# Which engine copies the turned attention weights out of PSUM

### Which function is being tuned?

```python
sc = jnp.einsum('bgrqd,bgkd->bgrqk', qi, k, preferred_element_type=jnp.float32)
p = jax.nn.softmax(sc, axis=-1).astype(v.dtype)
return jnp.einsum('bgrqk,bgkd->bgrqd', p, v)
```

### What does the change do?

In A, C, gq, both ca, both na and both df, ACT makes the copies of all jobs; 88 of them were DVE's. B, whose jobs have up to three copies each, keeps the alternation, and ml is as it was.

```diff
-        attA = Attention("A", jobs, probA, turnedA, A_HEADS, stA)
+        attA = Attention("A", jobs, probA, turnedA, A_HEADS, stA, all_act=True)
...
-        attC = Attention("C", jobs, probC, turnedC, C_HEADS, stC)
+        attC = Attention("C", jobs, probC, turnedC, C_HEADS, stC, all_act=True)
...
-        att_gq = Attention("gq", jobs, prob_gq, turned_gq, E_Q, st_gq)
+        att_gq = Attention("gq", jobs, prob_gq, turned_gq, E_Q, st_gq, all_act=True)
...
-                self.att = Attention(tag, jobs, prob, turned, CA_HEADS, self.st)
+                self.att = Attention(tag, jobs, prob, turned, CA_HEADS, self.st, all_act=True)
...
-            z.att = Attention(z.tag, jobs, z.prob, z.turned, H4, z.st)
+            z.att = Attention(z.tag, jobs, z.prob, z.turned, H4, z.st, all_act=True)
...
-            z.att = Attention(z.tag, jobs, z.prob, z.turned, 4, z.st)
+            z.att = Attention(z.tag, jobs, z.prob, z.turned, 4, z.st, all_act=True)
```

### What does the profiler show before the change?

How to read it: one execution, slowest core, us unless ns; L and a number is a source line. 1 busy time by engine, 2 the same in 40 slices (tenths; PEclk the granted TensorE clock), 3 DMA queues, 4 the chain that set the end, 5 groups by cost and what they waited for, 6 DMA issues and landing times.

```text
span 2546.3 us, 29041 instructions
## 1 busy us (share of the span) xinstructions
PE 2256.4 (89%) x11240; PEld 1820.6 (72%) x11240; DVE 1361.6 (53%) x2323; ACT 1050.7 (41%) x1658; POOL 176.0 (7%) x171
## 2 busy tenths in 40 slices
PE   7899788399884799979899999998997798999999
PEld 5788667355442688878678887877886687788877
DVE  1425363588775474475555553356557555555533
ACT  2324252277664344354443332244335444433322
POOL 2100100201102010210000001022000000000100
PEclk8799899599997899989999999999988999999999
DMA  7327411799997211102223332241110131233222
GB/s 234 117 93 169 108 67 38 295 337 376 380 382 258 65 38 34 67 17 100 67 66 99 99 96 86 99 141 40 57 50 1 67 100 54 79 99 100 99 87 79
DMA packets 137919, 308.23 MB, mean 121 GB/s; under 512 B 16643, under 2 KB 84227, under 8 KB 124815
## 3 DMA queue, kind: packets, MB, share of 16 engines
q1 hardware_dynamic: 118384, 242.32, 27.2%
q0 software_dynamic: 19392, 63.98, 8.3%
HBM read 275.25 MB, written 38.33 MB: 123 GB/s over the span
## 4 chain that ended last, share of the span: by engine, by line
PE 54%; DVE 8%; ACT 3%; issue 3%; DMA 0%; POOL 0%; DVEq 0%; POOLq 0%; ACTq 0%
PE bank L349 15%; PE bank L351 15%; PE bank L350 15%; PE bank L345 5%; PE bank L789 1%; PE bank L558 1%; ACT w_hi L512 1%; DVE prob_df L857 1%; DVE w_lo L422 0%; DVE prob_na L857 0%; ACT w_hi L417 0%; ACT prob_na L868 0%; DVE w_lo L519 0%; DMA y<-rows_out,dest 0%; DVE st_ca L874 0%
## 5 line engine op out<-in xcount | busy, mean ns | idle before, releaser
L422 DVE TENSOR_TENSOR w_lo<-raw,w_hi 128x2048 fp32r<-128x2048 f32 (+1 forms) x107 | 248.0, 2317 | 396.2 <-ACT w_hi L417 396.2
L417 ACT CAST w_hi<-raw 128x2048 fp32r<-128x2048 f32 (+1 forms) x107 | 202.7, 1894 | 413.5 <-PE bank L351 413.5
L349 PE MATMUL bank<-hT_hi,w_hi 128*128 128x512 f32 x888 | 349.1, 393 | 0.1
L350 PE MATMUL bank<-hT_lo,w_hi 128*128 128x512 f32 x888 | 348.0, 392 | 0.0
L351 PE MATMUL bank<-hT_hi,w_lo 128*128 128x512 f32 x888 | 348.0, 392 | 0.0
L349 PE MATMUL bank<-w_hi,hT_hi 128*128 128x512 f32 (+4 forms) x832 | 304.2, 366 | 11.3 <-DVE hT_lo L576 4.5
L350 PE MATMUL bank<-w_lo,hT_hi 128*128 128x512 f32 (+4 forms) x832 | 302.1, 363 | 0.0
L351 PE MATMUL bank<-w_hi,hT_lo 128*128 128x512 f32 (+4 forms) x832 | 301.7, 363 | 0.0
L349 PEld LDWEIGHTS bank<-hT_hi,w_hi 128*128 128x128 f32 x888 | 168.4, 190 | 36.7 <-issue 2.0
L350 PEld LDWEIGHTS bank<-hT_lo,w_hi 128*128 128x128 f32 x888 | 168.4, 190 | 35.2
L351 PEld LDWEIGHTS bank<-hT_hi,w_lo 128*128 128x128 f32 x888 | 168.1, 189 | 35.4
(11 more groups left out here) (602 smaller groups left out, 3810.3 us busy)
## 6 DMA issues: line engine op xcount, KB each, us to landing
gate_up<-in_w_experts SPq DMA_DIRECT2D x64, 1024.0 KB, 26.3
raw<-in_ffn_w_up SPq DMA_DIRECT2D x88, 512.0 KB, 4.5
down<-in_w_experts SPq DMA_DIRECT2D x32, 1024.0 KB, 27.7
raw<-in_ffn_w_down SPq DMA_DIRECT2D x22, 1024.0 KB, 4.8
rows_in<-qB POOLq DMA_DIRECT2D x1, 12032.0 KB, 65.0
raw<-in_ev_w_in SPq DMA_DIRECT2D x10, 1024.0 KB, 5.0
xg<-rows_in POOLq DMA_DIRECT2D x32, 256.0 KB, 8.7
rows_out<-yo POOLq DMA_DIRECT2D x32, 256.0 KB, 6.5
```

The lines of the kernel that those rows point to most:

```text
L349: pe.matmul(dst, w[0], m[0], start=start, stop=False)
L350: pe.matmul(dst, w[0], m[1], start=False, stop=False)
L417: a.copy(h.hi[:, 0:n], raws[i % N_RAW][:, 0:n]).then_inc(*SCALAR.up("w hi", i))
L422: v.tensor_tensor(h.lo[:, 0:n], raws[i % N_RAW][:, 0:n], h.hi[:, 0:n].bitcast(F32), ALU.subtract).then_inc(*VECTOR.up("w lo", i))
```

### How long did it take before?

| what | before |
| --- | --- |
| median of 3 runs | 2546.38 us (2539.43 to 2548.18) |
| profiled execution, its span | 2548.09 us, 2546.3 us |
| busy: PE / DVE / ACT | 2256.4 / 1361.6 / 1050.7 us |
| granted TensorE clock, mean | 0.94 |
| copy of 128x512 for df: DVE L842, ACT L818, mean | 689 ns, 575 ns |
| copy of 128x256 for ca: DVE L842, ACT L818, median | 415 ns, 372 ns |
| PE's waits for DVE's copies: A, C, gq, ca, na, df | 5.3, 5.3, 3.7, 9.9, 9.7, 16.8 us |
| DVE / ACT / PE busy, 1912 to 1951 us (df0) | 30.45 / 21.57 / 32.69 us |
| DVE / ACT / PE busy, 1962 to 2007 us (df1) | 32.27 / 23.58 / 32.32 us |
| DVE / ACT / PE busy, 941 to 1006 us (gq) | 37.89 / 35.13 / 61.27 us |

### What did the forecast say?

TensorE bounds the attentions' first halves, a ring of ACT and DVE their second. Exits 8, df0 4 and df1 2 make 14 us, less 1 or 2 for swallowed exits: 2534 us, between 2520 and 2546.

### Faster or slower?

New time over old: 0.9933, so faster.

The changed kernel took 2522.92 us, the median of 8 runs (2519.63 to 2524.67), against 2543.12 us before (8 runs, 2532.28 to 2548.18): 20.2 us or 0.8% less by the medians. The ratio of the comparison, 0.9933 with a 95% interval of 0.9917 to 0.9949, is not the quotient of these medians (0.9921); by it the gain is 17 us, between 13 and 21. The time lies inside the predicted range, near its lower end; the likeliest case had about 12 us of gain, from the 2546.4 us of the three runs then known.

A forecast was written before the change was run, and what follows sets the result against it.

The forecast's parts named there:

- the likeliest case: Whole kernel: 2534 us; chances: faster 0.68, within 0.3% 0.25, slower 0.07.
- TensorE's waits there were slack: Attentions: most of the 50.7 us TensorE waits for DVE's copies is slack; moving them only lets it wait elsewhere.
- the forecast's 14 us of gain: Attentions: exits 8 us, df0 4 us and df1 2 us, before taking off 1 or 2 for swallowed exits.
- the exits: Attentions: ACT's copy precedes the exp, product done sooner; about 1.5 us each in na0, na1, about 1 elsewhere: 8 us.
- A, C and gq with "about 1 us" each: Exits of A, C and gq: product done sooner, about 1 us each, within the 8 us for exits.
- df0 is paced by DVE: df0 from 1919 to 1943: DVE sets the pace, four copies stand in its chain, exit on top: 4 us.
- df1 and the cross attentions: df1: two copies on the chain, the last behind output work, 2 us; cross attentions: exits about 1 us each.
- The strongest way to slower: Cross and df steps: ACT with all copies queued runs exps late, half a microsecond in 16 steps: 2554 us; slower 0.07.

### Why was the prediction right, and where it was too small?

**The main cause.** TensorE no longer stands for a copy that DVE makes only after its next maximum. In the ring, the eight steps from an attention's middle on in which ACT and DVE also split the next stage's weights, TensorE waited 1.4 to 2.0 us for it in two or three of the four odd steps of A, C, gq, na and ca, and 0.2 to 0.6 us in a step after the change. It therefore came out of the ring one product behind, and often at the half clock of 1.2 GHz. With only eight of the 88 copies moved, those of C and gq in that stretch, the stretches behind it took 13.75 and 11.52 us where they had taken 16.34 and 14.21 (the full change: 13.75 and 11.73), and the kernel took 2532.6 us beside 2538.7 us of before. With the last two odd copies of each attention alone it took 2530.9 beside 2541.2 us: half of the 20 us.

The 16.34 of C is not fixed: a kernel that left C alone took 14.56 at full clock, so by that one trace 0.8 us of C's 2.6 are the product in arrears and the rest is clock. With DVE's load put back in full and the copies left on ACT, 13.4 us of gain stayed. So about two thirds come from the copy's place in time, and at most a third, 20.2 - 13.4 = 6.8 us (5.6 by the ratios), from a shorter DVE queue. df0 shows 3.1 us of that third; another 2.7 us of it lie in A's first eight steps and went with the granted clock (0.71 against 1.00), which did not follow the copies. The intervals of the two ratios (0.9917 to 0.9949 and 0.9936 to 0.9975) overlap, so the third is rough.

**Right within the ring: TensorE's waits there were slack.** The forecast took most of the 50.7 us that TensorE waited for DVE's copies for slack. A step of the ring (ACT's cast, DVE's low part, DVE's maximum, ACT's exp) took 2.65 us in A, C and gq, 2.88 in na and df1 and 2.17 in the cross attentions, before and after alike. DVE's copy ran beside the exp and ACT's copy runs in ACT's wait for DVE, 1.07 us of which are still left in na0 with the copy made. TensorE's waits for copies fell by 31.4 us, from 50.7 to 19.3, and the time by 20.2 of which part is clock: less was slack than the forecast's 14 us of gain meant.

**Right in kind, mis-sized: the exits.** The exit is the stretch from the last exp to the last product. The forecast had 1.5 us in each na; measured 1.2 and 1.7. In na1 the mechanism was not the forecast's: before the change TensorE ran there at a granted clock of 0.50 and was still busy when DVE's last copy of the ring ended, so it did not wait for it at all. In df0 the exit went from 6.5 to 3.4 us, 3.1 where the forecast meant 1.2 (4 us less four copies of 0.70), or 1.9 with the last of the four copies, which belongs to the exit. The forecast priced the wait and left out the clock at which the backlog is worked off. In df0 16 products and their transposes ran at a granted clock of 0.57 before and 1.00 after. Had na's exits run at full speed too, as the one of na0 did when only the last two odd copies were moved, each would have been worth about 3.2 us. So a wait shortly ahead of such a burst of 16 products costs up to its own length and, where the clock has fallen, 1 to 2 us more in the burst.

The chain of before in df0 shows it (start us, length us, engine, tile and line):

```profile
1926.01 0.69 DVE turned_df L842
...
1931.43 0.70 DVE turned_df L842
...
1942.90 0.70 DVE turned_df L842
...
1943.64 2.07 PE bank L345 x8
1945.71 0.85 PE bank L789 x4
1946.57 2.97 PE bank L345 x16
```

Sixteen products in 2.97 us there, in 1.88 after the change. The copies at 1926.01 and 1931.43, with the one at 1922.68, are the three ahead of the exit; the one at 1942.90 begins 0.1 us before the last exp and is the exit's.

The Trainium skill, "TensorE: Matmul & The Clock Gate", section "What's actually happening", says that the throttled state is the default and that activity releases it, and its section "HAM oscillation — how this bites in real kernels" tells of bursts that each start cold after a wait. The traces agree in kind: in the windows over the ring's end in C and gq the granted clock was 0.86 and 0.84 with waits of 1.4 to 1.7 us in them, and 1.00 in both once the waits were 0.34.

**Mis-sized: A, C and gq with "about 1 us" each.** C gave 4.4 and gq 2.8 us. The forecast saw in them an exit like the others, but their ring ends eight steps ahead of the exit, and TensorE is the bound there. A product in arrears and a half clock at that point are paid in full: 2.6 us of C and 2.5 of gq lie between the ring's end and the last exp, and the exits themselves gave 0.4 and 0.3. C gained another 1.1 us in its first half, and kept it with DVE's load back. A gave 3.3 us: 0.5 in its exit, and 2.7 in its first eight steps, which ran at a granted clock of 1.00 after the change and of 0.71 before. A kernel that left A alone had 0.84 there and was 1.1 us shorter, and one with A as in the changed kernel had 0.69 and was 0.7 shorter. So those 2.7 us are clock, and no run ties them to the copies.

**Right in kind: df0 is paced by DVE.** Its gain was forecast as 4 us with the exit, and was 6.7. The part ahead of the exit was 3.5 us, where the forecast had three copies of 0.70 in the chain, 2.1; with DVE's load put back, 3.1 of the 6.7 us went. With ACT making all copies in A and df0 alone, df0 took 32.2 us as with the full change, before 38.8.

**Too high: df1 and the cross attentions.** df1 gave 0.9 us of 2. It gained 1.2 us in its first half and lost 0.3 in its exit, which the forecast had counted as a gain. The last copy no longer stands behind DVE's work of the output but behind 1.5 us of ACT's own, and the products behind it ran at the half clock. The chain of before (first line) and of after shows it:

```profile
2004.75 1.17 PE bank L345 x8
```

```profile
1976.69 0.48 ACT turned_df L818
...
1977.21 3.80 PE bank L345 x16
```

The first cross attention became 0.7 us longer and the second 0.2 shorter, where the forecast had a gain of 1 each. Their exits were 0.3 and 0.9 us shorter, but from the first to the eighth exp they took 7.6 and 7.3 us in place of 6.7. The granted clock in their first halves was 0.84 and 0.87, before 1.00. ACT's queue is not shown to be the cause: with all copies on ACT and DVE's load kept these steps took 6.7 at a clock of 1.00, and in a run that changed only A and df0 they took 7.6 and 8.1 at 0.84 and 0.83.

**Luck.** The range was wide enough for terms that missed on both sides: C, gq and df0 gave about 8 us more than forecast, df1 and the cross attentions 3.6 less, and A's 2.3 us above forecast are mostly clock that the change is not shown to have brought.

**The strongest way to slower did not come.** The forecast feared that ACT, with all copies in its queue, would run its exps late in df and the cross attentions, for 2554 us. They were not late; the rings kept their lengths, and ACT grew by 35 us of busy time with no visible price but that of df1's exit. A copy of 128x512 also costs ACT less, 0.58 us against DVE's 0.69.

**Why not leave the copies on DVE and only make them earlier?** With DVE's copies at the head of the step the kernel took 2535.5 us beside 2541.2, a ratio of 0.999 whose interval (0.9972 to 1.0008) holds 1; a small gain is neither shown nor excluded. The long waits ahead of the exits went (na 2.2 us shorter each), but DVE's next maximum then stood behind a copy for which TensorE had not yet turned the weights, and df1 got 2.4 us longer. The Trainium skill, "TensorE: Matmul & The Clock Gate", section "Architectural detail: the array is 16× 32×32, not 1× 128×128", says that ACT and DVE take their queues in strict order. The trace agrees: in gq's first half the exps came 1.14 and 2.44 us apart in turn. ACT, whose exp behind the copy waits for DVE in most steps (12.7 us in na0 before), can better afford to wait there; that this is why is argued and not tested.

**Open.** How the gain of the exits divides between waiting and clock in each stage, since where the clock falls differs from run to run, and what sets it in the first steps of A and of the cross attentions.

### What carries over to other kernels?

Look at where in an engine's queue a hand-over stands, not only at whether the engine has time for it: an evacuation belongs ahead of the instruction that will wait, on the engine that would be idle there. When a stage in which another ring sets the pace is followed by one that TensorE bounds, a wait of TensorE that looks like slack can leave it a product in arrears; read the granted clock over the end of such a stage before calling the wait free. A few instructions can hold most of the gain: here 8 and 18 of 88 copies brought 6 and 10 of 20 us (7 and 10 of 17 by the ratios). And before a stage's gain is put down to the change, compare its granted clock in both traces: the same 48 matmuls of A took TensorE 8.2 us or 10.9.

### What did the runs show of the hardware beyond what was expected?

- Waits of TensorE of 1.4 to 1.7 us for the copies of odd jobs went with a granted clock of 0.84 to 0.86 over the end of the ring in C and gq; the same work with a wait of 0.34 us in each step had 1.00. Not every stage went that way: the first halves of the cross attentions had 1.00 before and 0.84 and 0.87 after, df1's exit 0.73 and 0.53. The mean over the kernel rose from 0.940 to 0.948.
- The kernel before spread over 21 us (2528.05 to 2549.04 in the runs beside the experiments), the changed kernel over 5 (2519.63 to 2524.67 in 8 runs). The counts are unequal (42 and 8), but even of its own first eight runs the kernel before spread over 16 us. Within one kernel the time goes with the granted clock: of the 42, the 14 at a mean of 0.938 to 0.940 took 2541.9 to 2549.0 us, the six at 0.947 or 0.948 took 2528.1 to 2537.2. The changed kernel's eight had 0.947 to 0.951. At 0.947 or 0.948 the median is 2532.2 us before and 2522.9 after, so about 9 us of the gain stand at an equal mean clock. The rest goes with the clock, which was itself higher after the change.
- A maximum over a 128x512 tile in SBUF took DVE 0.686 us and a copy of the same size out of PSUM 0.691.
